# The squared relu of a feed-forward layer: from GpSimd to VectorE

### Which function is being tuned?

```python
h = rmsnorm(x, norm_mix_g)
u = h @ w_in                                   # 3584 columns: gate_b, gate_c, v, x_r, g
y_conv = gate_b * causal_dwconv(gate_c * v, conv_w)
xr     = causal_dwconv(x_r, rnn_conv_w) + rnn_conv_b
y_rnn  = rg_lru(xr, w_a, b_a, w_x, b_x, lru_lambda) * gelu(g)
y = concat([rmsnorm(y_conv, g_norm_conv), rmsnorm(y_rnn, g_norm_rnn)])
x = x + y @ w_out
h = rmsnorm(x, norm_mlp_g)
z = square(relu(h @ w_mlp_in))                 # 4096 columns
x = x + z @ w_mlp_out
out = rmsnorm(x, final_norm_g)
```

### Which lines change?

The step `z` moves from GpSimd's program to VectorE's, at the same places of `PLAN`; its semaphore is renamed with it (`g_z` to `v_z`), and the helper `relu_no` is renamed `ffn_no`. The instruction, its operands and its types stay as they are.

```diff
                         for f in range(8):
                             if g == 8:
-                                e.wait_ge(g_z, 32 * c + 8 * q + f + 1)
+                                e.wait_ge(v_z, 32 * c + 8 * q + f + 1)
...
                     elif kind == "relu":
-                        n = relu_no(c, i)
+                        n = ffn_no(c, i)
                         e.wait_ge(p_W, 64 * c + i + 1)
                         if n >= NRT:
-                            e.wait_ge(g_z, n + 1 - NRT)
+                            e.wait_ge(v_z, n + 1 - NRT)
                         act(rt[n % NRT][:], banks[5 + (64 * c + i) % 3][:], AF.Relu).then_inc(a_rl, 1)
...
             @block.vector
...
+                    elif kind == "z":
+                        n = ffn_no(c, i)
+                        e.wait_ge(a_rl, n + 1)
+                        e.tensor_tensor(out=zb[:, i % 8, :], in0=rt[n % NRT][:], in1=rt[n % NRT][:], op=ALU.mult).then_inc(v_z, 1)
...
             @block.gpsimd
...
-                    elif kind == "z":
-                        n = relu_no(c, i)
-                        e.wait_ge(a_rl, n + 1)
-                        e.tensor_tensor(out=zb[:, i % 8, :], in0=rt[n % NRT][:], in1=rt[n % NRT][:], op=ALU.mult).then_inc(g_z, 1)
```

More of the change, by code:

```diff
@@ L305, in build @@
         v_cv, v_ct, v_cy, v_ysR, v_ysC = sem("v_cv"), sem("v_ct"), sem("v_cy"), sem("v_ysR"), sem("v_ysC")
-        v_wo, v_add, v_fin = sem("v_wo"), sem("v_add"), sem("v_fin")
+        v_wo, v_z, v_add, v_fin = sem("v_wo"), sem("v_z"), sem("v_add"), sem("v_fin")
         g_pre, g_his, g_hst, g_y = sem("g_pre"), sem("g_his"), sem("g_hst"), sem("g_y")
-        g_prA, g_hsA, g_z = sem("g_prA"), sem("g_hsA"), sem("g_z")
+        g_prA, g_hsA = sem("g_prA"), sem("g_hsA")
         def mix_in(n):
@@ L327, in mlp_in, with ffn_no @@
             return slot, d_fr[slot], 16 * len(range(16 + (slot - 16) % NMLP, n + 1, NMLP))
-        def relu_no(s, i):
+        def ffn_no(s, i):
             return 32 * s + 8 * (i // 16) + i % 8
@@ L495, in _ @@
                             if i3 % 16 < 8:
-                                e.wait_ge(a_rl, relu_no(s3, i3) + 1)
+                                e.wait_ge(a_rl, ffn_no(s3, i3) + 1)
                             else:
-                                e.wait_ge(v_add, relu_no(s3, i3) + 1)
+                                e.wait_ge(v_add, ffn_no(s3, i3) + 1)
                         bank = banks[5 + u % 3]
```

### What did one profiled run look like?

The page is one execution under the profiler, slowest core; times in us unless marked ns, Lnnn a source line. Parts: engine busy times, 40 slices in busy tenths (PEclk is TensorE's granted clock), DMA queues, the critical chain, the costliest instruction groups (busy, mean ns, idle before and its releaser), DMA issues.

```text
span 1738.6 us, 24827 instructions; the slowest of 8 cores (1729.9 to 1738.6 us)
## 1 busy us (share of the span) xinstructions
PE 1578.4 (91%) x7072; PEld 694.4 (40%) x7072; DVE 909.1 (52%) x1158; ACT 883.5 (51%) x1509; POOL 465.1 (27%) x610
## 2 busy tenths in 40 slices
PE   4567999999999998999999999999999999999997
PEld 1222344444434443444434444444434444344443
DVE  1465355636555375644557355563655446573322
ACT  3673566436662466625664356633666246642212
POOL 1220233213331133321332123321333113331321
PEclk9888999999999999999999999999999999999999
DMA  8997579957332463344623364333733345331632
GB/s 190 208 213 227 161 185 228 213 193 242 124 142 99 184 199 131 141 165 147 222 106 138 146 193 171 121 122 129 234 146 146 113 166 182 122 132 63 216 123 97
DMA packets 43331, 281.63 MB, mean 162 GB/s; under 512 B 4928, under 2 KB 4928, under 8 KB 13120
## 3 DMA queue, kind: packets, MB, share of 16 engines
q1 hardware_dynamic: 39456, 252.78, 41.0%
q0 software_dynamic: 3744, 27.26, 9.6%
HBM read 263.25 MB, written 44.04 MB: 177 GB/s over the span
## 4 chain that ended last, share of the span: by engine, by line
PE 46%; ACT 14%; DVE 13%; issue 12%; POOL 7%; DMA 6%; ACTq 1%; DVEq 0%; POOLq 0%; SPq 0%
PE bank L521 15%; PE bank L509 11%; PE bank L488 10%; PE bank L456 8%; ACT s_tr L527 6%; DVE s_acc L664 4%; DVE s_acc L707 4%; POOL s_gl L819 3%; DVE s_ti L703 3%; DMA s_fring<-wf 3%; DMA ws<-s_fring 2%; PE bank L417 2%; POOL s_z L833 2%; ACT s_rt L527 2%; ACT s_xh L527 1%
## 5 line engine op out<-in xcount | busy, mean ns | idle before, releaser
L521 PE MATMUL bank<-s_z,s_fring 128*128 128x512 bf16 x2048 | 481.6, 383 | 39.1 <-POOL s_z L833 33.9
L509 PE MATMUL bank<-s_hTb,s_fring 128*128 128x512 bf16 x2048 | 466.9, 379 | 12.7 <-DVE s_x L758 12.7
L833 POOL TENSOR_TENSOR s_z<-s_rt 128x512 bf16<-128x512 f32 x256 | 298.7, 1170 | 560.6 <-ACT s_rt L527 560.5
L456 PE MATMUL bank<-s_hTa,s_mring 128*128 128x512 bf16 x1664 | 399.1, 385 | 20.5 <-DMA s_mring<-wf 10.7
L521 PEld LDWEIGHTS bank<-s_z,s_fring 128*128 128x128 bf16 x2048 | 200.9, 98 | 293.8 <-issue 65.7
L758 DVE TENSOR_TENSOR s_x<-bank,s_x 128x512 f32<-128x512 f32 x256 | 171.8, 685 | 255.2 <-PE bank L521 255.0
L509 PEld LDWEIGHTS bank<-s_hTb,s_fring 128*128 128x128 bf16 x2048 | 199.2, 98 | 255.5 <-issue 19.2
L527 ACT ACTIVATE s_sq<-s_x 128x512 bf16<-128x512 f32 x192 | 119.3, 627 | 336.9 <-DVE s_x L747 208.6
L456 PEld LDWEIGHTS bank<-s_hTa,s_mring 128*128 128x128 bf16 x1664 | 164.9, 99 | 226.3 <-issue 38.7
L664 DVE SCALAR_TENSOR_TENSOR s_acc<-s_xh,s_pv,s_acc 128x512 f32<-128x512 f32 x192 | 160.9, 838 | 111.8 <-ACT s_acc L527 63.2
L527 ACT ACTIVATE s_rt<-bank 128x512 f32<-128x512 f32 x256 | 150.0, 590 | 122.0 <-PE bank L509 121.2
(11 more groups left out here) (58 smaller groups left out, 1149.8 us busy)
## 6 DMA issues: line engine op xcount, KB each, us to landing
s_fring<-ws SPq DMA_DIRECT2D x112, 1024.0 KB, 6.0
s_mring<-ws SPq DMA_DIRECT2D x70, 1024.0 KB, 6.7
s_fring<-wf POOLq DMA_DIRECT2D x20, 1024.0 KB, 17.0
ws<-s_fring SPq DMA_DIRECT2D x20, 1024.0 KB, 11.7
s_x<-x SPq DMA_DIRECT2D x32, 512.0 KB, 12.7
y<-s_x SPq DMA_DIRECT2D x32, 512.0 KB, 5.8
s_mring<-wf POOLq DMA_DIRECT2D x6, 1024.0 KB, 35.4
ws<-s_mring SPq DMA_DIRECT2D x6, 1024.0 KB, 26.2
```

The costliest lines, as they stand in the source:

```text
L456: mm = e.matmul(banks[pos % 2][:], lhsT=wv[:, k, k0:k0 + 128], rhs=hTa[:, k, :], start=(k == 0), stop=(k == 7))
L509: mm = e.matmul(bank[:], lhsT=wv[:, k, f0:f0 + 128], rhs=hTb[:, k, :], start=(k == 0), stop=(k == 7))
L521: mm = e.matmul(bank[:], lhsT=wv[:, f % 4, j * 128:(j + 1) * 128], rhs=zb[:, f, :], start=(f == 0), stop=(f == 7))
L833: e.tensor_tensor(out=zb[:, i % 8, :], in0=rt[n % NRT][:], in1=rt[n % NRT][:], op=ALU.mult).then_inc(g_z, 1)
```

### How fast was the old version?

| | before |
|---|---|
| time, median of 3 runs | 1741.71 us (1740.73 to 1741.92) |
| profiled execution | 1740.18 us |
| span of its slowest core | 1738.6 us (the others from 1729.9 us) |
| TensorE matmul busy | 1578.4 us, 91% |
| VectorE busy | 909.1 us, 52% |
| ScalarE busy | 883.5 us, 51% |
| GpSimd busy | 465.1 us, 27% |
| of that, the step `z` (line 833) | 298.7 us, 256 times, mean 1170 ns |

### What was predicted before the run?

The prediction took in-order TensorE to bound the kernel where the change acts: 32 us gained at quarter ends over eight chunks, less 12 us of longer recurrence and norm waits, about 20 us, to 1722 us, between 1700 and 1748 us.

### Did it help?

Faster: a run takes 0.63% less time than it did.

The changed kernel takes 1730.55 us (median of 4 runs), the kernel before 1741.35 us (median of 4). The ratio of the runs is 0.9937, with an interval of 0.9917 to 0.9956: 10.8 us faster.

A forecast was written before the change was run, and what follows sets the result against it.

The forecast's parts named there:

- the relief at the quarter ends: TensorE's wait for z at each quarter's eighth relu: about 2.5 of 4.5 us a chunk expected to go.
- the slow pace behind it: TensorE's nine matmuls after the 2.04 us wait in a chunk's worst quarter: 1.5 us a chunk expected to go.
- the waits of the recurrence: TensorE's waits for converted convolution output and normalised tiles: to grow 1.5 us a chunk, 12 us, from squares delaying VectorE's recurrence.
- The square's price: One square on VectorE estimated at 0.69 us, from its undisturbed product of two SBUF tiles; 256 make about 177 us.
- The rival: On VectorE, a square behind a waiting recurrence step delays relu, ScalarE and feed-forward banks: 1774 us; chance of slower 0.20.
- Both terms of that sum: 32 us gained at TensorE's quarter ends over eight chunks, against 12 us lost at waits for recurrence and normalised tiles.

### Why was the prediction right in direction and range, and where its steps failed?

**The main cause.** The kernel got 10.8 us faster because GpSimd no longer squares while VectorE works. With the second product fed from a constant tile, so that TensorE waits for no square, GpSimd's full squares gave 1725.01 us, squares of 32 columns 1692.14 us: 32.9 us for squares that no instruction of TensorE needs. With the change made and GpSimd squaring again beside it into an unread tile, the kernel took 1806.62 us instead of 1730.55 us, though ScalarE and VectorE waited hardly longer for GpSimd's other steps (112.4 against 109.1 us, 34.2 against 34.4 us). In the changed kernel the gain stands in TensorE's waits between 400 and 1600 us: 6.9 of the 10.3 us by which they fell are at the converted convolution output (the recurrence's input to TensorE) and 4.5 us at the first products, 2.0 us at z, while others grew a little.

Some 22 of the 33 us did not reach the time: 7.5 us went to VectorE's longer work (1699.62 us with its full squares and no reader), and about 15 us are lost because the wait for z, no longer in sum, costs more in the changed kernel. Taking it away brings 1741.35 - 1725.01 = 16.3 us in the kernel before (15.1 us by the 1740.15 us it took beside that run), where other waits take over, the one for the converted output going from 12.1 to 22.2 us; it brings 1730.55 - 1699.62 = 30.9 us in the changed kernel, where that wait goes from 5.2 to 10.6 us only. So -32.9 + 7.5 + 14.6 = -10.8 us. That the sum closes shows nothing, as its last term is the difference that remains.

**How GpSimd lengthens VectorE's work.** The groups of VectorE by shape (mean ns before the second bar), three of the kernel before and the same three of the changed kernel:

```profile
L758 DVE TENSOR_TENSOR s_x<-bank,s_x 128x512 f32<-128x512 f32 x256 | 171.8, 685 | 255.2 <-PE bank L521 255.0
...
L664 DVE SCALAR_TENSOR_TENSOR s_x<-s_x,s_pv,s_rsAF 128x512 f32<-128x512 f32 x64 | 62.0, 1036 | 22.5 <-ACT s_rsAF L527 22.5
L703 DVE TENSOR_TENSOR s_ti<-s_ti,s_acc 128x512 f32<-128x512 f32 x64 | 61.5, 961 | 7.0 <-ACT s_ti L527 7.0
...
L762 DVE TENSOR_TENSOR s_x<-bank,s_x 128x512 f32<-128x512 f32 x256 | 172.1, 686 | 196.2 <-PE bank L521 189.0 <-remote 6.3
...
L664 DVE SCALAR_TENSOR_TENSOR s_x<-s_x,s_pv,s_rsAF 128x512 f32<-128x512 f32 x64 | 44.3, 745 | 2.9 <-ACT s_rsAF L527 2.9
...
L703 DVE TENSOR_TENSOR s_ti<-s_ti,s_acc 128x512 f32<-128x512 f32 x64 | 43.9, 686 | 7.0 <-ACT s_ti L527 7.0
```

The sum of a PSUM bank and an SBUF tile took 685 ns in the kernel before and takes 686 ns now. The final scaling, from two SBUF tiles, fell from 1036 to 745 ns, the recurrence's product from 961 to 686 ns. The means that fell like this are of instructions with two SBUF tiles (and a little, 755 to 707 ns, of one that reads a single tile); where no squares ran beside them, as at the scaling ahead of the projections, such an instruction took 742 ns before and after. The Trainium skill, GPSIMD Engine Reference, section Specifications, says that GpSimd shares its SBUF interfaces with VectorE, with contention for VectorE instructions in a two-port mode or with two SBUF inputs. These traces agree: the SBUF pairs were lengthened, by 291 and 275 ns in the two means above, and the PSUM sum was not.

The timeline of the kernel before says more about how. First two GpSimd squares and a VectorE product that begins during the second, then a scan of VectorE that begins ahead of two squares:

```profile
1030.62 2.75 POOL L833 TENSOR_TENSOR s_z<-s_rt 128x512 bf16<-128x512 f32 x2 [0.99 <-ACT s_rt L527]
...
1032.40 1.52 DVE L703 TENSOR_TENSOR s_ti<-s_ti,s_acc 128x512 f32<-128x512 f32 x1
...
1133.17 1.28 DVE L707 TENSOR_TENSOR_SCAN s_acc<-s_a,s_hstate,s_ti 128x512 f32<-128x512 f32 x1 [0.17 <-DVE s_ti L703]
...
1133.49 2.98 POOL L833 TENSOR_TENSOR s_z<-s_rt 128x512 bf16<-128x512 f32 x2 [4.69 <-ACT s_rt L527]
```

The product ends at 1033.92 us, 0.55 us after the square at 1033.37 us. All 21 of the 64 products that began during a square ended 0.55 us after it and took 1.52 us; the 28 steps of the recurrence's convolution that did ended 0.55 us after it, too, and took 1.34 us. The 35 steps of the convolution that had begun ahead of a square kept their 0.75 us, and the scan its 1.28 us; there GpSimd's square took longer, at least 1.30 us instead of 1.04 us. So in this trace the two don't slow each other evenly: the one that starts second waits, here nearly until the other is done.

**The step that failed: the relief at the quarter ends.** A chunk's feed-forward units go in four quarters, and at the end of each TensorE needs the last squares. The forecast took 2.5 of the 4.5 us a chunk out of this wait for z, and with the slow pace behind it held that to be the whole gain. The wait fell by 2.0 us in all of 400 to 1600 us, six chunks. The first quarter's 2.04 us shrank to 0.34 and 0.22 us, and the low clock behind them went, but the third quarter's 0.49 us became 2.77 us with the low clock behind that: the last square stood behind three convolution steps that VectorE could have taken later. With that one square put ahead of them the changed kernel took 1708.75 us. So 22 us of what could be had were lost to one place in VectorE's order. The forecast also read the row's 25 waits as 25 quarters of 1.13 us; in the chunk at 1000 us the waits were 2.04 us, 0.89 and 1.07 us, 0.49 us and none. The 4.5 us a chunk are right, but not spread over the quarters.

**The step that failed the other way: the waits of the recurrence.** TensorE's waits for the recurrence and the norms were to grow by 12 us because squares stand between VectorE's steps. They shrank: at the converted output from 12.1 to 5.2 us, at the first products, which wait for VectorE's sums, from 11.0 to 6.5 us. The forecast had the shortening in hand, 1.52 against 0.69 us for one product, but counted it only as busy time of VectorE, not as time on the path.

**What a wait is worth.** The forecast took a wait's time as what its end would bring. With the eighth square of the first quarter taken ahead of GpSimd's product in the kernel before, the 2.04 us vanished and the kernel took 1739.87 us against 1741.47 us: other waits took over.

**The square's price.** An estimated 0.69 us; the mean is 783 ns and the median 692 ns, as 28 of the 256 squares began during GpSimd's product with the gelu and took 1.57 us on the mean. That is 198.1 us in all instead of 177 us.

**The rival** that put the slower end at 1774 us was a square behind a waiting step of the recurrence, which holds back the relu two tiles later. It was there, and cheap: ScalarE's relus waited 27.7 us for VectorE's squares, in 14 waits, and never for GpSimd's, but no row of TensorE's waits names a relu; the kernel with no reader of z has the same 27.7 us, and all of VectorE's squares cost it 7.5 us. What did cost was a square behind convolution steps that waited for nothing.

**Right, and in part by luck.** The time, 1730.55 us, lies inside 1700 to 1748 us; the gain is 10.8 us where about 20 us was forecast. Both terms of that sum had the wrong mechanism, and their errors went against each other: the relief at the quarter ends hardly came, and the loss at the recurrence was a gain.

### What carries over to other kernels?

Before work is put on GpSimd because it is idle, look at the means of VectorE's instructions with two SBUF inputs, and compare them with the same instruction when GpSimd is quiet: the difference is what the idle engine costs VectorE, and it can be paid on the path even where nobody waits for GpSimd's result. When a step is moved to another engine, look at what now stands right ahead of it in that engine's order; here one step in the wrong place cost twice what the move brought. The sum of a wait is no forecast of what its end brings, until the wait that stands behind it is known.

### What did the runs show of the hardware that was not expected?

Which of two engines is delayed hung on which began first, by the 0.55 us above. The scan shows both: 1.28 us, as alone, where it began ahead of a square, and 1.91 us where the square, put ahead of GpSimd's product, had begun 0.22 us earlier. VectorE's product of one tile by a per-partition scalar (line 667) took 0.48 us with GpSimd quiet at 1032.22 us and 1.52 us while GpSimd multiplied at 1124.27 us of the same run of the changed kernel, the largest factor of all, though it reads only one tensor; the same section of the Trainium skill's GPSIMD Engine Reference names two-port modes beside two SBUF inputs, which fits, but no run here shows in which mode this instruction went.
